# Attention rows normalised by ScalarE from two alternating PSUM banks, with the head weight moved into the transposed eviction

## The diff under test

ScalarE now squares a finished query tile straight from PSUM; VectorE sums the squares and, after the root, takes the reciprocal; ScalarE scales the tile by it, one copy a head, from PSUM into SBUF. The copy of the tile and the multiplications on VectorE are gone. Query tiles alternate between banks 6 and 7, and each is transposed back into its own bank. The head weight is loaded as one value per partition and multiplied in after the transposition, where the high and low parts are made. Steps of the loop at which these pieces are issued move by up to one.

```diff
         ident = cst[:, C_ID:C_ID + P]
-        lamv, gsub = A(A_LAM, 4 * HD), A(A_GSUB, P)
+        lamv, gsub = A(A_LAM, 4 * HD), st[:, 56:57]
         slots = A(6784, P)
...
         s_a, s_atr, s_ate, s_pv = sem("weights_done"), sem("weights_transposed"), sem("weights_t_out"), sem("pv_done")
-        s_oc = sem("o_copied")
+        s_oc, s_o2 = sem("o_reciprocals"), sem("o_squared")
         s_os, s_or, s_on, s_ot, s_oh_, s_ol = (sem(n) for n in ("o_squares", "o_root", "o_normed", "o_transposed", "o_hi", "o_lo"))
...
                 sp.dma_start(lamv[:, i * HD:(i + 1) * HD], a[n].to_broadcast([P, HD])).then_inc(s_cst, 16)
-            sp.dma_start(gsub, a["subln_g"].to_broadcast([P, P])).then_inc(s_cst, 16)
-            with nc.allow_non_contiguous_dma("512 words"):
+            with nc.allow_non_contiguous_dma("640 words"):
+                sp.dma_start(gsub, a["subln_g"].rearrange("a p -> p a")).then_inc(s_cst, 16)
                 sp.dma_start(psc[:], a["pool_scale"][0].rearrange("(g p) -> p g", p=P)).then_inc(s_cst, 16)
...
+            def o_square(i):
+                if i < 4:
+                    act_e.wait_ge(s_pv, 4 * i + 4)
+                else:
+                    act_e.wait_ge(s_vd, i - 3)
+                if i:
+                    act_e.wait_ge(s_os, i)
+                act_e.activation(o_sq, ps[:, 6 + i % 2, :], ACT.Square).then_inc(s_o2, 1)
+
             def o_root(i, n):
...
+            def o_scale(i):
+                act_e.wait_ge(s_oc, i + 1)
+                if i:
+                    act_e.wait_ge(s_ot, i)
+                for h in range(H):
+                    e = act_e.activation(o_nat[:, P * h:P * h + P], ps[:, 6 + i % 2, P * h:P * h + P], ACT.Copy, scale=st[:, 28 + h:29 + h])
+                e.then_inc(s_on, 1)
+
             def o_hi(i):
                 act_e.wait_ge(s_ot, i + 1)
-                src = ps[:, 7, :].rearrange("p (h c) -> p h c", c=P)
+                src = ps[:, 6 + i % 2, :].rearrange("p (h c) -> p h c", c=P)
                 if i < 4:
-                    act_e.activation(t_hi[:, 4:8, P * i:P * i + P], src, ACT.Copy).then_inc(s_oh_, 1)
+                    act_e.activation(t_hi[:, 4:8, P * i:P * i + P], src, ACT.Copy, scale=gsub).then_inc(s_oh_, 1)
                 else:
-                    act_e.activation(sample_cols(t_hi, i - 4), every_32(src), ACT.Copy).then_inc(s_oh_, 1)
+                    act_e.activation(sample_cols(t_hi, i - 4), every_32(src), ACT.Copy, scale=gsub).then_inc(s_oh_, 1)
...
             def weights_t(i):
...
                         o_root(i // 4 - 1, P)
-                    if i >= 8 and i % 4 == 0:
+                    if i >= 5 and i % 4 == 1:
+                        o_square(i // 4 - 1)
+                    if i >= 7 and i % 4 == 3:
+                        o_scale(i // 4 - 1)
+                    if i >= 9 and i % 4 == 1:
                         o_hi(i // 4 - 2)
+            o_hi(2)
             def sample_exp(t):
...
             page_t(0)
+            o_square(3)
             page_t(1)
...
             page_t(2)
+            o_scale(3)
             page_t(3)
...
             norm2_sums(1)
+            o_square(4)
             o_root(4, P)
+            o_scale(4)
             norm2_sums(2)
             o_hi(4)
+            o_square(5)
             o_root(5, P)
+            o_scale(5)
             h2_out(0)
...
             def o_squares(i):
+                v.wait_ge(s_o2, i + 1)
                 if i > 0:
-                    v.wait_ge(s_ot, i)
-                v.tensor_copy(o_nat, ps[:, 6, :]).then_inc(s_oc, 1)
-                v.wait_ge(s_oc, i + 1)
-                link(v.tensor_tensor(o_sq, o_nat, o_nat, ALU.mult))
+                    v.wait_ge(s_on, i)
                 v.tensor_reduce(st[:, 28:32], o_sq.rearrange("p (h c) -> p h c", c=P), AX, ALU.add).then_inc(s_os, 1)
-            def o_norm(i):
-
-                ov = o_nat.rearrange("p (h c) -> p h c", c=P)
+            def o_recip(i):
                 v.wait_ge(s_or, i + 1)
-                link(v.reciprocal(st[:, 28:32], st[:, 28:32]))
-                link(v.tensor_tensor(ov, ov, st[:, 28:32].unsqueeze(2).to_broadcast([P, 4, P]), ALU.mult))
-                v.tensor_tensor(ov, ov, gsub.unsqueeze(1).to_broadcast([P, 4, P]), ALU.mult).then_inc(s_on, 1)
+                v.reciprocal(st[:, 28:32], st[:, 28:32]).then_inc(s_oc, 1)
             def o_lo(i):
                 v.wait_ge(s_oh_, i + 1)
-                src = ps[:, 7, :].rearrange("p (h c) -> p h c", c=P)
+                src = ps[:, 6 + i % 2, :].rearrange("p (h c) -> p h c", c=P)
                 if i < 4:
-                    v.tensor_tensor(t_lo[:, 4:8, P * i:P * i + P], src, t_hi[:, 4:8, P * i:P * i + P].bitcast(F32), ALU.subtract).then_inc(s_ol, 1)
+                    v.scalar_tensor_tensor(out=t_lo[:, 4:8, P * i:P * i + P], in0=src, scalar=gsub, in1=t_hi[:, 4:8, P * i:P * i + P].bitcast(F32),
+                                           op0=ALU.mult, op1=ALU.subtract).then_inc(s_ol, 1)
                 else:
-                    v.tensor_tensor(sample_cols(t_lo, i - 4), every_32(src), sample_cols(t_hi, i - 4).bitcast(F32), ALU.subtract).then_inc(s_ol, 1)
+                    v.scalar_tensor_tensor(out=sample_cols(t_lo, i - 4), in0=every_32(src), scalar=gsub, in1=sample_cols(t_hi, i - 4).bitcast(F32),
+                                           op0=ALU.mult, op1=ALU.subtract).then_inc(s_ol, 1)
             def bias_max(i):
...
                     bias_max(i + 1)
+                if i % 4 == 2 and i >= 6:
+                    o_squares(i // 4 - 1)
+                if i % 4 == 3 and i >= 7:
+                    o_recip(i // 4 - 1)
                 weights(i)
-                if i % 4 == 1 and i >= 5:
-                    v.wait_ge(s_pv, i - 1)
-                    o_squares(i // 4 - 1)
-                if i % 4 == 2 and i >= 6:
-                    o_norm(i // 4 - 1)
-                if i % 4 == 0 and i >= 8:
+                if i % 4 == 1 and i >= 9:
                     o_lo(i // 4 - 2)
             def page_t(g):
...
             page_t(0)
-            v.wait_ge(s_pv, 16)
             o_squares(3)
             page_t(1)
-            o_norm(3)
+            o_recip(3)
             page_t(2)
...
             link(v.memset(sel, 0.0))
-            v.wait_ge(s_vd, 1)
             o_squares(4)
             residual(2)
-            o_norm(4)
+            o_recip(4)
             sample_weights(1)
-            v.wait_ge(s_vd, 2)
             o_squares(5)
             norm2(0)
-            o_norm(5)
+            o_recip(5)
             norm2(1)
...
             def o_transposes(i, n):
                 pe.wait_ge(s_on, i + 1)
-                if i:
-                    pe.wait_ge(s_ol, i)
                 for h in range(H):
-                    last = pe.transpose(ps[:, 7, P * h:P * h + n], o_nat[0:n, P * h:P * h + P], ident[0:n, 0:n])
+                    last = pe.transpose(ps[:, 6 + i % 2, P * h:P * h + n], o_nat[0:n, P * h:P * h + P], ident[0:n, 0:n])
                 last.then_inc(s_ot, 1)
...
                     qt, h = (i - 1) // 4, (i - 1) % 4
-                    if h == 0 and qt:
-                        pe.wait_ge(s_oc, qt)
-                    if h == 2 and qt:
+                    if h == 0 and qt >= 2:
+                        pe.wait_ge(s_ol, qt - 1)
+                    if h == 3 and qt:
                         o_transposes(qt - 1, P)
...
                     for k in range(qt + 1):
-                        last = pe.matmul(ps[:, 6, P * h:P * h + P], at_sb[:, (i - 1) % 2, P * k:P * k + P], v_nat[:, k, P * h:P * h + P], start=k == 0, stop=k == qt)
+                        last = pe.matmul(ps[:, 6 + qt % 2, P * h:P * h + P], at_sb[:, (i - 1) % 2, P * k:P * k + P], v_nat[:, k, P * h:P * h + P], start=k == 0, stop=k == qt)
                     last.then_inc(s_pv, 1)
...
             def page_transposes(g):
...
                     pe.wait_ge(s_smx, 1)
-                    pe.wait_ge(s_oc, 4)
+                    pe.wait_ge(s_ol, 3)
                 pe.wait_ge(s_kc, 2 * g + 2)
...
                 else:
-                    pe.wait_ge(s_oc, 5)
+                    pe.wait_ge(s_ol, 4)
                 for b in range(4):
...
                             v_rows = page[:, PAGES * b + k, P * h:P * h + P] if k < PAGES else v_nat[:, 4, P * h:P * h + P]
-                            last = pe.matmul(ps[32 * b:32 * b + 32, B_SV, P * h:P * h + P], p_cols[:, x:x + 32], v_rows,
+                            last = pe.matmul(ps[32 * b:32 * b + 32, B_SV + t, P * h:P * h + P], p_cols[:, x:x + 32], v_rows,
                                              start=k == 0, stop=k == PAGES, tile_position=(0, 32 * b))
```

## The program it belongs to

```python
def _diff_attn_block(q, qpos, k, v, kpos, slopes, lam):
    s = jnp.einsum('bqhcd,bkhcd->bhcqk', q, k, preferred_element_type=jnp.float32) * (HEAD_DIM ** -0.5)
...
    p = jax.nn.softmax(s, axis=-1)
    a = p[:, :, 0] - lam * p[:, :, 1]
    return jnp.einsum('bhqk,bkhe->bqhe', a.astype(v.dtype), v, preferred_element_type=jnp.float32)
...
    o = _diff_attention(q, k_all.reshape(B, Lk, N_HEADS, 2, HEAD_DIM), v_all, qpos, kpos, slopes, lam)
    o = (_rmsnorm(o, subln_g) * (1.0 - lambda_init)).astype(x.dtype).reshape(B, T, N_HEADS * VAL_DIM)
    mix = jnp.concatenate([pool_out, o], axis=-1) @ w_out
    h = x + mix
    ff = _moe(_rmsnorm(h, norm2_g).reshape(B * T, D), router_w, router_b, w1, b1, w2, b2)
```

## Where the time went without the edit

| | before |
|---|---|
| the profiled execution | 1590.11 us |
| span of its trace | 1588.3 us, granted TensorE clock 0.965 of full speed |
| whole span: PE, DVE, ACT, POOL busy | 1479.0, 1207.3, 1003.2, 436.0 us |
| 170 to 210 us (prompt attention): PE, DVE, ACT busy | 27.89, 38.05, 23.57 us |
| the same stretch: granted clock, DMA share | 0.71, 0.00 |
| 230 to 260 us (pages, output projection): PE, DVE, ACT busy | 28.88, 14.66, 10.77 us |

### Profiler output for the unedited kernel

One profiled execution on the slowest core, in us unless ns is written; L12 is line 12 of the kernel. 1 busy time (PEld: TensorE's weight loads), 2 busy tenths in 40 slices (PEclk: granted clock), 3 DMA queues, 4 the chain that ended last, 5 costly groups with the idle time before them and its releaser, 6 DMA issues.

```text
span 1588.3 us, 23687 instructions
## 1 busy us (share of the span) xinstructions
PE 1479.0 (93%) x7948; PEld 1244.8 (78%) x7949; DVE 1207.3 (76%) x1068; ACT 1003.2 (63%) x909; POOL 436.0 (27%) x439
## 2 busy tenths in 40 slices
PE   6998679786899999999999999999999999999993
PEld 6998358775688888888888888888888888888882
DVE  4312983355888888888888888888888888888882
ACT  4423542034577777777777777777777777777773
POOL 1100000014233333333333333333333333333330
PEclk9999689897999999999999999999999999999997
DMA  8423206547799999999999999999999999999985
GB/s 242 144 96 108 80 29 238 172 152 290 300 346 374 375 372 360 375 366 369 371 368 372 375 379 376 373 371 369 372 365 370 372 368 369 375 378 373 377 309 153
DMA packets 94416, 489.34 MB, mean 308 GB/s; under 512 B 10458, under 2 KB 23402, under 8 KB 45153
## 3 DMA queue, kind: packets, MB, share of 16 engines
q1 hardware_dynamic: 81689, 443.16, 73.8%
q0 software_dynamic: 12688, 45.65, 10.1%
HBM read 461.94 MB, written 27.02 MB: 308 GB/s over the span
## 4 chain that ended last, share of the span: by engine, by line
PE 85%; DVE 7%; DMA 4%; ACT 2%; issue 1%; SPq 1%; POOL 0%; POOLq 0%; DVEq 0%; ACTq 0%
PE ps L1681 65%; PE ps L1393 8%; PE ps L1660 4%; PE ps L1686 3%; DVE lo L981 1%; DMA raw<-cache_v 1%; PE ps L1654 1%; PE ps L1521 1%; SPq L429 1%; PE ps L1571 1%; DVE arena L1080 1%; DVE stats L1084 1%; ACT hi L674 1%; DMA arena<-h_rows,idx 1%; DVE arena L1096 1%
## 5 line engine op out<-in xcount | busy, mean ns | idle before, releaser
L981 DVE TENSOR_TENSOR lo<-raw,hi 128x2048 fp32r<-128x2048 f32 x268 | 605.4, 2289 | 136.5 <-ACT hi L674 136.5
L674 ACT ACTIVATE hi<-raw 128x2048 fp32r<-128x2048 f32 x268 | 498.5, 1908 | 68.6 <-PE ps L1681 61.1
L1681 PE MATMUL ps<-hi,t_hi 128*128 128x512 f32 x1536 | 446.8, 399 | 11.7 <-DVE t_lo L1275 5.2
L1681 PE MATMUL ps<-lo,t_hi 128*128 128x512 f32 x1536 | 434.5, 391 | 0.0
L1681 PE MATMUL ps<-hi,t_lo 128*128 128x512 f32 x1536 | 433.2, 390 | 0.0
L1681 PEld LDWEIGHTS ps<-hi,t_hi 128*128 128x128 f32 x1536 | 279.6, 189 | 76.1 <-DVE lo L981 12.1
L1681 PEld LDWEIGHTS ps<-lo,t_hi 128*128 128x128 f32 x1536 | 289.8, 189 | 62.6
L1681 PEld LDWEIGHTS ps<-hi,t_lo 128*128 128x128 f32 x1536 | 289.5, 188 | 60.7
L981 DVE TENSOR_TENSOR lo<-arena,hi 128x2048 fp32r<-128x2048 f32 x128 | 290.3, 2288 | 34.5 <-ACT hi L674 34.5
L674 ACT ACTIVATE hi<-arena 128x2048 fp32r<-128x2048 f32 x128 | 245.4, 1917 | 45.4 <-PE ps L1681 45.2
L633 POOL DMA_INDIRECT sum_rows<-arena,idx_s x32 | 51.5, 1610 | 419.6 <-ACT arena L893 419.6
(11 more groups left out here) (229 smaller groups left out, 1278.0 us busy)
## 6 DMA issues: line engine op xcount, KB each, us to landing
raw<-w SPq DMA_DIRECT2D x256, 1024.0 KB, 7.2
arena<-w SPq DMA_DIRECT2D x128, 1024.0 KB, 9.3
raw<-w_in SPq DMA_DIRECT2D x8, 1024.0 KB, 6.7
raw<-cache_k SPq DMA_DIRECT2D x32, 256.0 KB, 4.5
raw<-cache_v SPq DMA_DIRECT2D x32, 256.0 KB, 6.0
raw<-w_out SPq DMA_DIRECT2D x4, 1024.0 KB, 4.9
raw<-x_prompt SPq DMA_DIRECT2D x4, 512.0 KB, 3.9
arena<-x_prompt POOLq DMA_DIRECT2D x4, 512.0 KB, 5.8
```

The lines of the kernel that those rows point to most:

```text
L674: act_e.activation(hi[:, slot, :], raw_at(slot_raw), ACT.Copy).then_inc(s_hi, 1)
L981: v.tensor_tensor(lo[:, slot, :], raw_at(slot_raw), hi[:, slot, :].bitcast(F32), ALU.subtract).then_inc(s_lo, 1)
L1681: last = pe.matmul(ps[:, base_bank + b, :], lhs[l][:, row, :], r[:, ck.slot(j), at:at + 512], start=first_k and kk == 0 and q == 0, stop=F ...
```

## On the chip

Run time stayed within half a per cent, down by 0.3%.

The changed kernel takes 1583.32 us (median of 20 runs, 1580.46 to 1587.94), the kernel before 1588.7 us in the same set (20 runs, 1584.91 to 1591.92). The ratio is 0.997, with a 95% interval of 0.9961 to 0.9978: 3.5 to 6.2 us faster. Forecast were 8.5 us, from 1586.9 us, the median of the first three runs of the kernel before; the 20 runs put that kernel at 1588.7 us.

What follows compares the result with a forecast made beforehand. VectorE was taken to set the pace of the prompt attention. 8.6 us of removed passes plus 0.4 for the sample rows less 0.5 for late exponentials gave 8.5 us off 1586.9, so 1578.4 us, range 1574.5 to 1584.

Steps and rivals of the forecast that it cites:

- The main cause of the gain: Prompt attention, 170 to 222 us: VectorE sets the pace, busy 38.05 of 40 us; ScalarE and TensorE have room.
- the exponentials would still come before VectorE asks for them: Prompt loop: ScalarE's added work delays no exponential, except perhaps in the second query tile; 0.5 us taken off.
- The passes removed: Prompt loop: four VectorE passes over 128x512 leave the chain, 2.87 us a tile, three tiles, 8.6 us.
- 0.4 us saved by the second half of the sample rows: Before the first norm2 pass: VectorE's copy and square give way to a ScalarE eviction and square; 0.4 us saved.
- the shift reaches the end almost whole: Behind the prompt attention: pages, output projection, router and weight stream wait by events, so 8.5 us reach the end.
- The rival for the slower side: ScalarE in the loop: Square needs its own table, two more loads, 4.4 us a tile; 1591 us, chance of slower 0.05.
- the 0.5% that was held likeliest: Whole kernel: faster by over 0.5%, chance 0.58, against 0.37 for within 0.5%.

## Looking back

### Why the prediction was wrong

**The main cause of the gain was named rightly, and is shown.** VectorE set the pace of the prompt loop, and the change took four of its passes over 128x512 out of it for each of three query tiles. That loop, from the first bias pass to the last weighted sum, fell from 61.1 us to 54.4 us in the first trace of each kernel, and the time from 1588.7 to 1583.3 us. With four idle VectorE passes put back for each tile, and everything else as changed, the loop was 61.8 us again and the time 0.9999 of before (0.9986 to 1.0012); with eight, 70.4 us and 1598.0 us. So neither the second bank nor the waits that went with it made the gain.

**The step that failed first: that the exponentials would still come before VectorE asks for them, except perhaps in the second query tile, at 0.5 us.** The passes removed were put at 8.6 us, 2.87 for each tile; by the starts in the trace of before they stood on the chain for 2.79, so 8.4 in all. VectorE's busy time in the loop fell by 7.8 us, from 57.6 to 49.8: the twelve passes took 8.3, and 0.5 came back, most of it in one pass that took 0.88 us instead of 0.49 in that execution. The loop fell by 6.8. The largest piece of the shortfall is one wait of 1.41 us, in the last step of the loop, where the root of the third tile and a table load of 1.28 us hold up the last exponential on ScalarE. The Trainium skill ("ScalarE activation tables: per-element evaluation and per-set limits", section "What a function is on this engine") puts two functions of different sets one table load of 1283 ns apart, and the trace agrees with 1.28 us.

Before the change the root and the load stood ahead of that exponential too, but VectorE summed the squares before the last bias pass, and the load was over 0.4 us before the exponential could begin. The changed kernel sums them behind that pass and its maximum; ScalarE waits 0.87 us for the sum, and the exponential begins 2.2 us after its maximum. In the second tile it is as late (maximum at 191.01, exponential at 193.25 us), but there a further bias pass keeps VectorE busy; in the last step there is none.

With the root moved behind that exponential the wait was gone, the loop was 52.8 us, 8.5 less than the 61.4 us that three traces of the kernel before show in the mean, and the time 1580.3 us, 0.9944 of before (0.9928 to 0.9959). So the 8.6 us were nearly right, and the 0.5 us for late exponentials too little: the wait is 1.41 us in both traces of the changed kernel. Whether the sum ahead of the last bias pass would have been enough was not run. The round was judged by its sums, in which the second tile looked tightest; what counted was the order of the work at the one place where VectorE has nothing else to do.

**The second: 0.4 us saved by the second half of the sample rows.** The copy and the square did leave the chain, and the first pass of the second norm came 0.7 us earlier behind the sample products (2.20 against 2.88 us after the first expert weights are asked for). The third pass did not: it waits for the store that follows the first pass, and it came 12.5 to 12.9 us after the same point in three traces of the kernel before, and 13.0 in both of the changed kernel. With the sample rows put back on VectorE and the rest as changed, the first pass came 2.89 us after that point and the third 12.82; the time was 1584.4 us, against 1583.3 and 1584.4 for the changed kernel in two sets. So an earlier first pass brought no earlier third one. The store shares the transfers with 3 MB of expert weights, at a DMA share of 0.97 to 1.01; that they decide when it lands is read from this and was not tried. The forecast followed the chain up to the pass and not to what ended the next wait.

**The third: that the shift reaches the end almost whole.** Over the whole scale of the runs it holds; for the change itself the medians fall short of it. Against the kernel before (loop 61.4 us, the mean of three traces), the loop with the root moved is 8.5 us shorter and the time 8.2 us lower; with the passes put back it is 0.4 us longer and 0.9 us lower; with them put back twice, 9.0 us longer and 9.5 us higher. The changed kernel's loop is 6.8 us shorter and its time 5.4 us lower in one set of runs, 4.1 in the other. The 95% interval of the first set, 3.5 to 6.2 us, leaves 6.8 out; that of the second, 4.3 to 8.7, takes it in. The missing 1.4 us have no cause shown: behind the loop two executions of the changed kernel differ by 6 us (1364.9 and 1370.9 us from the last weighted sum to the end, against 1365.2 to 1367.8 before), 3.0 of them between the third and the fifth second-norm pass, where the clock that TensorE is granted differs too, and 2.8 ahead of the first. A steady loss of 1.6 us between the third pass and the fourth, suggested by the first pair of traces (13.6 us against 12.1), was refuted: two more traces of the kernel before show 13.6 us too.

**The rival for the slower side did not occur.** It had ScalarE's square in a table of its own, with two more loads a tile, and 1591 us. The trace shows the square of 0.60 us among the exponentials without a load of its own, and the four scaled copies in 1.14 us; the loads are seven, as before. For the copies the Trainium skill ("ScalarE: Activation LUTs", section "Table sets: the hidden batching unit") says the same: cheap functions such as copy stand in every set.

In sum: of the 8.6 us removed the loop gave 6.8 and the measured time 5.4, with nothing from the sample rows, against a forecast of 8.6 + 0.4 - 0.5 = 8.5 us. The measured 1583.3 us lies inside the range of 1574.5 to 1584, near its upper end, and 4.9 us above the forecast 1578.4: 3.1 us of gain that did not come, and 1.8 us by which the three runs that the forecast set out from (1586.9 us) were below the 20 runs of the same kernel (1588.7). The gain of 0.3% falls short of the 0.5% that was held likeliest.

### What to carry to other kernels

When work is taken from the engine that sets the pace, look for the place where it will first wait for the engine that got more: here the last step of a loop, where a root with its table load stood ahead of the exponential that everything waited for, and the root itself waited for a sum that the change had put one bias pass later on VectorE. With that root behind the exponential the loop was 1.5 and 2.0 us shorter than in the two traces of the changed kernel. A gain on a chain that next goes through a store has to be followed to the store's landing; where transfers are full, an earlier start may bring no earlier landing. And one trace of each kernel isn't enough for a difference of 1 or 2 us in a stage: take a second trace of the kernel before, too, before a stage is explained.

### What the runs showed of the hardware that was not expected

The clock granted to TensorE behind a short wait differed between executions of the same program. Ahead of the second router product TensorE waited 2.05 us in the first trace of the kernel before, and the clock stayed at 1.00, that is 2.4 GHz, through the 8.9 us that followed; in the third trace of the same kernel it waited 2.09 us, and the clock was 0.72 in the 3.2 us that followed. Behind a wait of 1.56 us after idle products it was 0.72 over 12.0 us. So the length of that wait alone did not decide, and 1.6 to 3 us hung on it.

A change of tables on ScalarE cost no more than the load itself: the root ended at 209.83 us, the load ran from 209.84 for 1.28 us, and the exponential began at 211.14. The Trainium skill ("ScalarE: Activation LUTs", section "What ACT_TABLE_LOAD costs") adds a drain of about 1380 ns to the 1283 ns of every switch; here the trace shows 1.31 us between the two functions, and the measurement decides.

24 idle fp32 products of 128x128 took 5.4 us on TensorE at full clock, two matrix instructions each, 0.22 us each; the four transposes of the same size that followed a little later in that trace took 0.39 us in all, from 322.17 us to the start of the next product. 12 of the idle products took 2.8 us.
